# Residual adds moved ahead of the attention weights in VectorE's order of an output unit

## The chip, the cores and the metric

The kernel runs on all eight cores of one Trainium2 chip, without any exchange between them: each core computes half of one of the four sequences (32 blocks of 128 rows, and up to four blocks of overlap ahead of them). A time is the device time of the slowest core, in microseconds. The profile shows one execution; its page and the views of its trace are of the slowest core, core 3, unless another is named.

## The reference

Each of four layers adds to x the output projection of two groups of heads, both computed from one input projection of the normalised rows:

```python
h = _rmsnorm(x, norm_g[l])
q, k, v, g_a, z_u, z_v, g_b = jnp.split(jnp.einsum('bsd,de->bse', h, w_in[l]), cuts, axis=-1)
q, k = _rmsnorm(q per head, q_norm[l]), _rmsnorm(k per head, k_norm[l])
attn = _swa_gqa_sinks(q, k, v, sinks[l], slopes) * jax.nn.silu(g_a)
sgu = _chunked_sgu(gelu(z_u), gelu(z_v), w_s[l], b_s[l]) * jax.nn.silu(g_b)
x = x + jnp.einsum('bse,ed->bsd', jnp.concatenate([attn, sgu], axis=-1), w_out[l])
```

The attention looks at the 128 positions up to its own, in blocks of 128 queries against the block before and the block itself. A score is reduced by slope times distance before the exponential, which the kernel does after it: it multiplies the exponential by a table of weights, exp(-slope x distance), zero outside the window.

## The kernel before

A layer is cut into tiles of four (some of three) row blocks; over the four layers there are 35 tiles. For one tile the stages follow one another: the projections z_u, z_v and gate b with the chunk mixing (which leaves the second half of the mixed rows in `m_zu`), then k, v and q, gate a, then the **output stage**, which does two things at once, and last the rest of the output projection, over `m_ga`.

In the output stage the attention is computed in units: a unit is one row block and one of two groups of heads, so a tile of four blocks has eight, a tile of three has six (268 units in the run). Between them stand pieces of the output projection over `m_zu`, made by the generator `slot_gen`: a piece is eight matmuls into one PSUM bank and one VectorE add of that bank into the residual rows `m_xr`. Each turn of the loop over units puts the following into the program:

- `att_OL` (line 606): on TensorE, eight matmuls with the weighted exponentials `m_pT`, over v (`m_vv`) and over ones (`m_ones_bf`), for unit i
- `unit_S`: on TensorE, four score matmuls (`m_zvq`, `m_kT`) for unit i+2
- `att_post` (line 621): on ScalarE the logarithm and exponential of the sums (`m_tf`), on VectorE one product into `m_tf`, on POOL one product into `m_ga`, for unit i
- `unit_E`, which calls `att_E` (line 589): on ScalarE four exponentials from PSUM to `m_ex`, on VectorE four products of `m_ex` and the table `m_wgt` into `m_pT`, for unit i+2. In the unit whose previous block may lie ahead of the sequence, two of the four have another form, with the flag `m_hv`
- two pieces of the output projection (`next(os_slots)` twice): 16 matmuls on TensorE, two adds on VectorE

Every engine runs its own instructions in the order in which they were put down, and waits by semaphores for what it reads or overwrites. A turn takes eight PSUM banks in rotation, two for `att_OL`, four for the scores, two for the pieces, so each piece overwrites the bank of the piece one unit earlier, once that has been added to `m_xr`. There are four `m_ex` buffers and eight `m_pT`.

Weights come as 1 MB slots (`m_wslot`), of which there are four, loaded three ahead from `scr`, a copy in bf16. In the tiles of four blocks of layers 0 to 2 (except the very first tile) that copy is made for the next layer: loads of `w_in` and `w_out` into `m_cst`, a cast on ScalarE into `m_cb`, a store to `scr`. No such step begins in the output stage. In the first tile of all the weights are cast on their way to the slots, one half by VectorE, one by ScalarE. Line 270 records operations of ScalarE, VectorE and POOL, line 279 matmuls, line 282 transposes, line 285 DMAs.

Of the kernel before, what the change touches and what calls it, by code (L numbers as in the profile page):

```python
# [132 lines left out]
NH = 4  # L133
# [41 lines left out]
def _main(nc, A, DEPTH, NOWN):  # L175
    S = Sched(nc)
    MUL, ADD = ALU.mult, ALU.add
    with ExitStack() as st:
        def sb(name, shape, dt):
            return st.enter_context(nc.sbuf_tensor("m_" + name, shape, dt))  # L180
# [7 lines left out]
        hv = sb("hv", [128, 1], F32)  # L188
# [18 lines left out]
        ex = [sb("ex%d" % i, [128, T], BF16) for i in range(4)]  # L207
        pT = [sb("pT%d" % i, [128, T], BF16) for i in range(8)]
# [8 lines left out]
        wgt4 = wgt[:, :].rearrange("p (h m n) -> p h m n", h=4, m=2)  # L217

        B = Buf
        Bcm, Bidb, Bones, Besk, Bqkg, Bkgn, Bhv, BgB, Bbias, BwsT, Bwgt = [B(n) for n in  # L220
            "cm idb ones esk qkg kgn hv gB bias wsT wgt".split()]
# [13 lines left out]
        Bex = [B("ex%d" % i) for i in range(4)]  # L235
        BpT = [B("pT%d" % i) for i in range(8)]
# [8 lines left out]
        def bank(b):  # L245
            return pp[b // 2][:, (b % 2) * 512:(b % 2) * 512 + 512]
# [17 lines left out]
        def turn(key, n=2):  # L264
            u = rot[key] % n
            rot[key] += 1
            return u

        def OP(eng, method, reads, writes, **kw):
            S.op(eng, lambda e: getattr(e, method)(**kw), reads=reads, writes=writes)  # L270

        def ACT(reads, writes, out, in_, func, **kw):
            OP("act", "activation", reads, writes, out=out, in_=in_, func=func, **kw)

        def TT(eng, reads, writes, out, in0, in1, op):
            OP(eng, "tensor_tensor", reads, writes, out=out, in0=in0, in1=in1, op=op)
# [145 lines left out]
        def next_w():  # L422
            i = wst["used"]
            wst["used"] += 1
            ahead = i + 1 if i < D0 else i + 3
            while wst["issued"] <= min(ahead, len(wq) - 1):
                k = wst["issued"]
                if direct(k):
                    direct_cast()
                else:  # L430
                    issue(k)
                wst["issued"] += 1
            if i >= D0:
                conv_tick()
            return slot_of(i)
# [87 lines left out]
        def proj_A(s, slots):  # L523
            b = nextpair()
            pv = pp[b // 2][:, :].rearrange("p (n f) -> p n f", n=4)
            w = wslot[s][:, :].rearrange("p (kc n) -> p kc n", kc=16)
            for i, n in enumerate(slots):
                for kc in range(16):
                    MM([Bws[s], BhT[n]], [PB[b + i // 2]], pv[:, i, :], hT[:, kc, n * 128:n * 128 + 128], w[:, kc, :],
                       kc == 0, kc == 15)  # L530
            return b

        def head_norm(b, nb):

            u = turn("q")
            pb = [PB[b], PB[b + 1]] if nb > 2 else [PB[b]]
            src = pp[b // 2][:, 0:nb * 256]
            ACT(pb, [Bsqf], out=sqf[:, 0:nb * 256], in_=src, func=AF.Square)
            OP("dve", "tensor_reduce", [Bsqf], [Bqs[u]], out=qs[u][:, 0:nb * 4],
               in_=sqf[:, 0:nb * 256].rearrange("p (h d) -> p h d", d=64), axis=mybir.AxisListType.X, op=ADD)  # L540
            ACT([Bqs[u]], [Bqs[u]], out=qs[u][:, 0:nb * 4], in_=qs[u][:, 0:nb * 4], func=AF.Ln, scale=1.0 / 64, bias=EPS)
            ACT([Bqs[u]], [Bqs[u]], out=qs[u][:, 0:nb * 4], in_=qs[u][:, 0:nb * 4], func=AF.Exp, scale=-0.5)
            TT("dve", pb + [Bqs[u]], [Bqn[u]], out=qn[u][:, 0:nb, :].rearrange("p n (h d) -> p (n h) d", d=64),
               in0=src.rearrange("p (h d) -> p h d", d=64),
               in1=qs[u][:, 0:nb * 4].unsqueeze(2).to_broadcast([128, nb * 4, 64]), op=MUL)
            return u

        def head_T(u, nb, l, gq, koff):

            b = nextbank()  # L550
            w = nb * 128
            for c in range(2):
                for n in range(nb):
                    TR([Bqn[u], Bidb], [PB[b]], bank16(b)[:, c * w + n * 128:c * w + n * 128 + 128],
                       qn[u][:, n, c * 128:c * 128 + 128], idb[:, :])
            src = bank16(b)[:, 0:2 * w].rearrange("p (c t) -> p c t", c=2)
            if gq is None:
                OP("dve", "tensor_copy", [PB[b]], [BkT], out=kT[:, :, koff:koff + w], in_=src)
            else:
                OP("dve", "tensor_scalar", [PB[b], Bqkg], Bz[2 * gq:2 * gq + 2], out=qT[:, 2 * gq:2 * gq + 2, 0:w], in0=src,  # L560
                   scalar1=qkg[:, l:l + 1], scalar2=None, op0=MUL)
# [16 lines left out]
        def att_S(n, jj):  # L578
            banks = [None] * 4
            for m in range(2):  # L580
                for hf in range(2):
                    rows = slice(64 * hf, 64 * hf + 64)
                    b = nextbank()
                    MM([BkT] + Bz[4 * jj:4 * jj + 4], [PB[b]], bank(b), kT[rows, jj, (n + m) * 128:(n + m + 1) * 128],
                       qT[rows, 4 * jj:4 * jj + 4, n * 128:(n + 1) * 128], True, True)
                    banks[2 * hf + m] = b
            return banks

        def att_E(n, jj, banks, masked):
            idx = [None] * 4  # L590
            for m in range(2):
                for hf in range(2):
                    h = 2 * jj + hf
                    b = banks[2 * hf + m]
                    u = rot["ex"] % 4
                    w = turn("ex", 8)
                    ACT([PB[b]], [Bex[u]], out=ex[u][:, :], in_=bank(b), func=AF.Exp, scale=0.125)
                    if masked and m == 0:
                        OP("dve", "scalar_tensor_tensor", [Bex[u], Bhv, Bwgt], [BpT[w]], out=pT[w][:, :], in0=ex[u][:, :],
                           scalar=hv[:, 0:1], in1=wgt4[:, h, m, :], op0=MUL, op1=MUL)  # L600
                    else:
                        TT("dve", [Bex[u], Bwgt], [BpT[w]], out=pT[w][:, :], in0=ex[u][:, :], in1=wgt4[:, h, m, :], op=MUL)
                    idx[2 * hf + m] = w
            return idx

        def att_OL(n, jj, idx):
            bO, bL = nextbank(), nextbank()
# [61 lines left out]
        def tile(l, ti, b0, nb, last, prev):  # L669
# [23 lines left out]
            for g in range(4):  # L693
                s = next_w()
                for cc in range(2):
                    j = 2 * g + cc
                    b = proj_B(s, cc, nb)
                    u = turn("g")
# [7 lines left out]
                    for half in range(2):  # L706
                        rows = slice(64 * half, 64 * half + 64)
                        TT("dve", [PB[bp], PB[bp + 1], Bbias], [Btf[u2]],
                           out=tf[u2][rows, 0:cols].rearrange("p (n t) -> p n t", n=nb),
                           in0=pv[rows, 0:nb, half * 128:half * 128 + 128],  # L710
                           in1=bias[rows, j, :].unsqueeze(1).to_broadcast([64, nb, 128]), op=ADD)
# [10 lines left out]
            E = {}  # L722

            def unit_S(i):
                n, jj = units[i]
                return att_S(n, jj)

            def unit_E(i, banks):
                n, jj = units[i]
                E[i] = att_E(n, jj, banks, b0 + n == NH)  # L730

            s = next_w()
            u = head_norm(proj_A(s, blocks), nb)
# [5 lines left out]
            for gq in range(4):  # L739
                s = next_w()  # L740
                u = head_norm(proj_A(s, blocks), nb)
                if gq == 3:
                    unit_E(0, unit_S(0))
                if held is not None:
                    head_T(held[0], nb, l, held[1], 0)
                held = (u, gq)
                if gq in (0, 2):
                    prep_b()
# [23 lines left out]

            os_slots = slot_gen(G_OS, zu, lambda e, n: Bzu[e])
            conv["on"] = False
            unit_E(1, unit_S(1))
            next(os_slots)
            next(os_slots)
            for i, (n, jj) in enumerate(units):
                mm = att_OL(n, jj, E[i])
                ahead = unit_S(i + 2) if i + 2 < len(units) else None  # L780
                att_post(l, n, jj, mm)
                if ahead is not None:
                    unit_E(i + 2, ahead)
                if i + 1 < len(units):
                    next(os_slots)
                    next(os_slots)
            for _ in os_slots:
                pass
            conv["on"] = conv_here
# [10 lines left out]
            step = max(1, (4 * nb - 3) // max(1, nprep))  # L800
# [105 lines left out]
```

How the kernel before makes its waits and increments, by code:

```python
                def body(eng):  # L97
                    waited = {}
                    for op in self.ops[ename]:
                        need = {}
                        for d in op.deps:
                            if d.is_dma:
                                s, v = dsem[d.sem_key], d.sem_val
                            else:
                                s, v = esem[d.eng], d.milestone
                            kk = id(s)
                            if waited.get(kk, 0) >= v:
                                continue
                            if kk not in need or need[kk][1] < v:
                                need[kk] = (s, v)
                        for kk, (s, v) in need.items():
                            eng.wait_ge(s, v)
                            waited[kk] = v
                        inst = op.fn(eng)
                        if op.is_dma:
                            inst.then_inc(dsem[op.sem_key], 16)
                        elif op.needs_inc:
                            inst.then_inc(esem[ename], 1)
                    if ename == "sp":
                        for k, cnt in self.dma_count.items():
                            eng.wait_ge(dsem[k], 16 * cnt)
```

## Time and profile before

| what | value |
|---|---|
| time, median of 3 runs | 8907.55 us (8310.77 to 9176.82) |
| profiled execution, time | 8373.95 us |
| its span, core 3 (slowest) | 8372.2 us |
| spans of the eight cores | 8282.1 to 8372.2 us |
| TensorE busy | 7929.5 us (95%) |
| VectorE busy | 2917.3 us (35%) |
| ScalarE busy | 3182.3 us (38%) |
| POOL busy | 653.4 us (8%) |
| moved by DMA | 1903.09 MB, mean 227 GB/s |

Engines: PE is TensorE's matmuls, DVE is VectorE, ACT is ScalarE, POOL is GpSimd. The last column in brackets of a timeline row is the idle time of the engine ahead of it and what ended that. The granted clock of TensorE is given as a share of its full 2.4 GHz.

### The profile page before, as it was taken

How to read it: one execution, taken by the hardware profiler on the slowest of the kernel's cores; microseconds unless marked ns; L12 is line 12 of the kernel's file. 1: busy time of each engine (PE TensorE's matmuls, PEld its weight loads, DVE VectorE, ACT ScalarE, POOL GpSimd, SP SyncE). 2: the span in 40 equal slices, each digit the busy share in tenths (PEclk: the TensorE clock that was granted, in tenths of full speed). 3: DMA queues.
4: the chain of work that ended last, by engine and by line, in shares of the span. 5: the costliest groups of instructions: out<-in, count | busy, mean ns of one | idle time of the engine just before them, and what ended most of it. 6: DMA issues, size and time to landing. Idle time of an engine off the chain costs nothing.

```text
span 8372.2 us, 141002 instructions; the slowest of 8 cores (8282.1 to 8372.2 us)
## 1 busy us (share of the span) xinstructions
PE 7929.5 (95%) x51492; PEld 4724.5 (56%) x51492; DVE 2917.3 (35%) x4025; ACT 3182.3 (38%) x5200; POOL 653.4 (8%) x614
## 2 busy tenths in 40 slices
PE   4699999999999999999999999999989999999999
PEld 2355555555566556655556655555545556566554
DVE  1333333432333433333333333343233343333323
ACT  2333444443333433344433334443334333333332
POOL 0000000000000000000000000000000000000000
PEclk8899999999999999999999999999999999999988
DMA  7887777778666678878777677777877545555443
GB/s 235 263 278 237 254 241 232 240 246 248 219 236 245 229 239 269 259 236 255 232 224 248 221 247 249 244 227 239 269 217 230 179 176 183 195 202 197 173 161 120
DMA packets 537250, 1903.09 MB, mean 227 GB/s; under 512 B 34432, under 2 KB 292608, under 8 KB 348416
## 3 DMA queue, kind: packets, MB, share of 16 engines
q1 hardware_dynamic: 536576, 1894.07, 69.3%
q8 instruction: 426, 6.98, 0.3%
q14 instruction: 248, 2.03, 0.1%
HBM read 1627.61 MB, written 266.34 MB: 226 GB/s over the span
## 4 chain that ended last, share of the span: by engine, by line
PE 78%; DMA 11%; SPq 4%; DVE 2%; ACT 2%; issue 2%; ACTq 0%; DVEq 0%; POOL 0%; POOLq 0%
PE pp L279 76%; DMA m_wslot<-scr 6%; DMA scr<-m_cb 4%; SPq L285 4%; PE pp L282 2%; DMA scr<-m_wslot 1%; DVE m_xr L270 1%; DVE m_pT L270 1%; ACT m_tf L270 0%; ACT m_ex L270 0%; DMA m_gB<-norm_g 0%; DVE m_hb L270 0%; ACT m_hb L270 0%; DVE m_qs L270 0%; DMA m_esk<-sinks 0%
## 5 line engine op out<-in xcount | busy, mean ns | idle before, releaser
L279 PE MATMUL pp<-m_hT,m_wslot 128*128 128x512 bf16 (+1 forms) x13440 | 2902.6, 375 | 160.6 <-ACT m_gbs L270 70.6
L279 PE MATMUL pp<-m_wslot,m_hT 128*128 128x256 bf16 x21568 | 2440.3, 276 | 110.8 <-DMA m_wslot<-scr 46.3
L279 PEld LDWEIGHTS pp<-m_wslot,m_hT 128*128 128x128 bf16 x21568 | 2129.2, 99 | 393.9 <-issue 120.1
L279 PEld LDWEIGHTS pp<-m_hT,m_wslot 128*128 128x128 bf16 x13440 | 1321.2, 99 | 1609.6 <-issue 305.1
L270 DVE TENSOR_TENSOR m_tf<-pp,m_bias 64x512 f32<-64x512 f32 (+1 forms) x560 | 372.6, 665 | 2441.7 <-PE pp L279 2380.3
L279 PE MATMUL pp<-m_wslot,m_zu 128*128 128x512 bf16 x4288 | 986.7, 384 | 93.5 <-DVE m_xr L270 89.6
L279 PE MATMUL pp<-m_wslot,m_ga 128*128 128x512 bf16 x4288 | 966.9, 383 | 5.0 <-ACT m_wslot L270 4.2
L270 DVE TENSOR_TENSOR m_pT<-m_ex,m_wgt 128x512 bf16<-128x512 bf16 x1056 | 565.3, 577 | 755.1 <-ACT m_ex L270 744.2
L270 DVE TENSOR_TENSOR m_xr<-m_xr,pp 128x512 f32<-128x512 f32 x1072 | 692.9, 680 | 280.9 <-PE pp L279 280.5
L279 PEld LDWEIGHTS pp<-m_wslot,m_zu 128*128 128x128 bf16 x4288 | 402.4, 98 | 667.6 <-issue 253.4
L279 PEld LDWEIGHTS pp<-m_wslot,m_ga 128*128 128x128 bf16 x4288 | 414.1, 99 | 495.8 <-issue 58.8
L270 POOL TENSOR_TENSOR m_zu<-m_tf,m_gbs 128x512 bf16<-128x512 f32 (+1 forms) x280 | 311.3, 1113 | 3952.2 <-DVE m_tf L270 3506.6
L270 POOL TENSOR_TENSOR m_ga<-m_tf,m_ga 128x512 bf16<-128x512 f32 x268 | 320.8, 1197 | 3730.4 <-ACT m_ex L270 2066.6
L270 ACT ACTIVATE m_cb<-m_cst 128x2048 bf16<-128x2048 f32 (+1 forms) x228 | 353.6, 1551 | 628.4 <-DMA scr<-m_cb 621.2
L270 ACT ACTIVATE m_tf<-pp,m_esk 128x128 f32<-128x128 f32 x1072 | 395.0, 368 | 417.8 <-PE pp L279 295.4
L270 ACT ACTIVATE m_ex<-pp 128x512 bf16<-128x512 f32 x1072 | 547.6, 596 | 0.4
L270 ACT ACTIVATE m_sqf<-pp 128x1024 f32<-128x1024 f32 (+2 forms) x179 | 174.1, 972 | 709.9 <-PE pp L279 709.5
L270 DVE SCALAR_TENSOR_TENSOR m_hb<-m_xs,m_stt,m_gB 128x2048 bf16<-128x2048 f32 x138 | 324.5, 2352 | 331.3 <-ACT m_stt L270 310.5
L270 DVE TENSOR_REDUCE m_qs<-m_sqf 128x16 f32<-128x1024 f32 (+2 forms) x179 | 207.0, 1156 | 630.6 <-ACT m_sqf L270 629.6
L270 ACT ACTIVATE m_gbs<-pp 128x512 bf16<-128x512 f32 (+1 forms) x280 | 160.3, 578 | 633.4 <-PE pp L279 632.7
L270 ACT ACTIVATE m_hT<-pp 128x1024 bf16<-128x1024 bf16 x276 | 282.3, 1023 | 281.0 <-PE pp L282 264.0
L270 ACT ACT_TABLE_LOAD x176 | 225.8, 1283 | 376.8 <-PE pp L279 319.3
(47 smaller groups left out, 3349.6 us busy)
## 6 DMA issues: line engine op xcount, KB each, us to landing
m_wslot<-scr SPq DMA_DIRECT2D x1028, 1024.0 KB, 8.6
x_scr<-m_xr SPq DMA_DIRECT2D x102, 1024.0 KB, 15.6
m_xs<-x_scr SPq DMA_DIRECT2D x102, 1024.0 KB, 6.7
m_xr<-x_scr SPq DMA_DIRECT2D x99, 1024.0 KB, 13.8
m_cst<-w_in SPq DMA_DIRECT2D x98, 1024.0 KB, 13.7
scr<-m_cb SPq DMA_DIRECT2D x180, 512.0 KB, 11.2
m_cst<-w_in SPq DMA_DIRECT2D x112, 512.0 KB, 12.3
m_xs<-x SPq DMA_DIRECT2D x32, 1024.0 KB, 7.1
```

Source lines behind the costliest of these rows:

```text
L270: S.op(eng, lambda e: getattr(e, method)(**kw), reads=reads, writes=writes)
L279: S.op("pe", lambda e: e.matmul(out, lhsT=lhsT, rhs=rhs, start=start, stop=stop), reads=reads, writes=writes)
L282: S.op("pe", lambda e: e.transpose(out=out, in_=in_, identity=identity), reads=reads, writes=writes)
L285: S.dma(lambda e: e.dma_start(**kw), reads=reads, writes=writes, key=key, waw=waw, eng=eng, chain=chain)
```

## The change

`att_E` now puts down only the four exponentials on ScalarE, and returns a function `step(k)` that puts down the products of one half: `step(0)` the two for the previous block's keys, `step(1)` the two for the block's own. The new function `two_slots` puts down a piece of the output projection, then `step(0)`, another piece, then `step(1)`. Ahead of the stage, for unit 0, both steps follow the exponentials at once, as before.

```diff
         def att_E(n, jj, banks, masked):
-            idx = [None] * 4
+            idx, todo = [None] * 4, []
+
+            def weigh(u, w, h, m):
+                if masked and m == 0:
+                    OP("dve", "scalar_tensor_tensor", [Bex[u], Bhv, Bwgt], [BpT[w]], ...)
+                else:
+                    TT("dve", [Bex[u], Bwgt], [BpT[w]], ...)
+
             for m in range(2):
                 for hf in range(2):
...
                     ACT([PB[b]], [Bex[u]], out=ex[u][:, :], in_=bank(b), func=AF.Exp, scale=0.125)
-                    if masked and m == 0:
...
+                    todo.append((u, w, 2 * jj + hf, m))
                     idx[2 * hf + m] = w
-            return idx
+
+            def step(k):
+                for t in todo[2 * k:2 * k + 2]:
+                    weigh(*t)
+            return idx, step
...
-            unit_E(1, unit_S(1))
-            next(os_slots)
-            next(os_slots)
+            def two_slots(step):
+                for k in range(2):
+                    next(os_slots)
+                    if step is not None:
+                        step(k)
+
+            two_slots(unit_E(1, unit_S(1)))
             for i, (n, jj) in enumerate(units):
                 mm = att_OL(n, jj, E[i])
                 ahead = unit_S(i + 2) if i + 2 < len(units) else None
                 att_post(l, n, jj, mm)
-                if ahead is not None:
-                    unit_E(i + 2, ahead)
+                step = unit_E(i + 2, ahead) if ahead is not None else None
                 if i + 1 < len(units):
-                    next(os_slots)
-                    next(os_slots)
+                    two_slots(step)
```

VectorE in the output stage of a tile behind the first, from the second unit's product on; `m_xr<-m_xr,pp` is an add of a piece, `m_tf<-pp,m_tf` the product of `att_post`. Before:

```order
L270 TENSOR_TENSOR m_tf<-pp,m_tf 128x512
L270 TENSOR_TENSOR m_pT<-m_ex,m_wgt 128x512 x4
L270 TENSOR_TENSOR m_xr<-m_xr,pp 128x512 x2
L270 TENSOR_TENSOR m_tf<-pp,m_tf 128x512
L270 TENSOR_TENSOR m_pT<-m_ex,m_wgt 128x512 x4
L270 TENSOR_TENSOR m_xr<-m_xr,pp 128x512 x2
```

And with the change:

```order
L270 TENSOR_TENSOR m_tf<-pp,m_tf 128x512
L270 TENSOR_TENSOR m_xr<-m_xr,pp 128x512
L270 TENSOR_TENSOR m_pT<-m_ex,m_wgt 128x512 x2
L270 TENSOR_TENSOR m_xr<-m_xr,pp 128x512
L270 TENSOR_TENSOR m_pT<-m_ex,m_wgt 128x512 x2
L270 TENSOR_TENSOR m_tf<-pp,m_tf 128x512
```

The two adds of a turn now stand ahead of the products, the second one between the two pairs. The rows of TensorE are the same in both programs.

VectorE in the very first tile, where a weight cast stands between two units, with buffer numbers. Before:

```order
L270 SCALAR_TENSOR_TENSOR m_pT5<-m_ex1,m_hv,m_wgt 128x512
L270 TENSOR_TENSOR m_pT6<-m_ex2,m_wgt 128x512
L270 TENSOR_TENSOR m_pT7<-m_ex3,m_wgt 128x512
L270 CAST m_wslot0<-m_cst0 128x2048
L270 TENSOR_TENSOR m_xr0<-m_xr0,pp0 128x512
L270 TENSOR_TENSOR m_xr1<-m_xr1,pp0 128x512
```

And with the change:

```order
L270 CAST m_wslot0<-m_cst0 128x2048
L270 TENSOR_TENSOR m_xr0<-m_xr0,pp0 128x512
L270 SCALAR_TENSOR_TENSOR m_pT4<-m_ex0,m_hv,m_wgt 128x512
L270 SCALAR_TENSOR_TENSOR m_pT5<-m_ex1,m_hv,m_wgt 128x512
L270 TENSOR_TENSOR m_xr1<-m_xr1,pp0 128x512
L270 TENSOR_TENSOR m_pT6<-m_ex2,m_wgt 128x512
```

The cast, which belongs to the first piece's weight slot, stands ahead of the products now, where it stood behind them.

## Rows read from the trace of the kernel before

**Rows 1.** The page: busy time by engine, and the chain by engine.
```profile
PE 7929.5 (95%) x51492; PEld 4724.5 (56%) x51492; DVE 2917.3 (35%) x4025; ACT 3182.3 (38%) x5200; POOL 653.4 (8%) x614
...
PE 78%; DMA 11%; SPq 4%; DVE 2%; ACT 2%; issue 2%; ACTq 0%; DVEq 0%; POOL 0%; POOLq 0%
```

**Rows 2.** Waits of TensorE, whole span: us in total, times, longest us.
```profile
PE pp L279 <- DVE m_xr L270: 89.6, 105, 1.8
PE pp L279 <- ACT m_gbs L270: 85.0, 15, 20.8
PE pp L279 <- DMA m_wslot<-scr: 59.3, 31, 10.6
```

**Rows 3.** The same view from 6400 to 7850 us, six tiles.
```profile
PE pp L279 <- DVE m_xr L270: 16.5, 18, 1.5
```

**Rows 4.** Timeline of two output units: start us, us, engine, operation, idle before.
```profile
7289.12 0.62 PE L279 MATMUL pp<-m_pT,m_vv 128*64 128x512 bf16 x4
...
7294.20 0.62 PE L279 MATMUL pp<-m_pT,m_vv 128*64 128x512 bf16 x4
...
7295.82 1.27 DVE L270 TENSOR_TENSOR m_xr<-m_xr,pp 128x512 f32<-128x512 f32 x2
...
7296.64 3.61 PE L279 MATMUL pp<-m_wslot,m_zu 128*128 128x512 bf16 x16 [0.84 <-DVE m_xr L270]
...
7297.82 2.04 ACT L270 ACTIVATE m_ex<-pp 128x512 bf16<-128x512 f32 x4
7298.09 0.69 DVE L270 TENSOR_TENSOR m_tf<-pp,m_tf 128x512 f32<-128x512 f32 x1 [1.00 <-ACT m_tf L270]
7298.70 2.38 DVE L270 TENSOR_TENSOR m_pT<-m_ex,m_wgt 128x512 bf16<-128x512 bf16 x4
7298.92 1.20 POOL L270 TENSOR_TENSOR m_ga<-m_tf,m_ga 128x512 bf16<-128x512 f32 x1 [3.98 <-DVE m_tf L270]
7300.18 0.62 PE L279 MATMUL pp<-m_pT,m_vv 128*64 128x512 bf16 x4
...
7301.00 1.27 DVE L270 TENSOR_TENSOR m_xr<-m_xr,pp 128x512 f32<-128x512 f32 x2
...
7301.82 3.61 PE L279 MATMUL pp<-m_wslot,m_zu 128*128 128x512 bf16 x16
...
7305.37 0.62 PE L279 MATMUL pp<-m_pT,m_vv 128*64 128x512 bf16 x4
```

**Rows 5.** VectorE by tile, m_xr and m_pT: duration ns min/median/max, first and last start.
```profile
L270 DVE TENSOR_TENSOR m_xr<-m_xr,pp x1072: 670/679/690, 387.6 to 8365.5; 128x512 f32<-128x512 f32 x179
...
L270 DVE TENSOR_TENSOR m_pT<-m_ex,m_wgt x1056: 408/416/1395, 335.6 to 8325.4; 128x512 bf16<-128x512 bf16 x176
L270 DVE SCALAR_TENSOR_TENSOR m_pT<-m_ex,m_hv,m_wgt x16: 739/748/1650, 397.4 to 6603.4; 128x512 bf16<-128x512 bf16 x16
```

**Rows 6.** Span and mean granted clock: core 3 and the two dies.
```profile
core 3: 8372.2 us, clock 0.974
...
die 0 (median of its cores): 8345.4 us, clock 0.973
die 1 (median of its cores): 8293.7 us, clock 0.983
```

**Rows 7.** Windows: engines' busy us, granted clock, DMA share, GB/s; core 3, then core 0.
```profile
7600.00:7890.00 290.00, 287.38 (x1906) 175.48 (x1905) 86.75 (x119) 92.41 (x158) 20.55 (x19) 1.00 0.58 207
7900.00:8368.00 468.00, 465.28 (x2490) 249.74 (x2488) 153.66 (x217) 132.89 (x246) 35.34 (x33) 0.81 0.37 135
...
400.00:800.00 400.00, 393.72 (x2270) 219.65 (x2269) 129.10 (x177) 155.26 (x235) 29.93 (x26) 0.88 0.77 239
```

**Rows 8.** Timeline of core 3, unit starts in the stretch at 0.81.
```profile
8009.46 0.72 PE L279 MATMUL pp<-m_pT,m_vv 128*64 128x512 bf16 x4
...
8015.57 0.72 PE L279 MATMUL pp<-m_pT,m_vv 128*64 128x512 bf16 x4
```

More of the change, by code:

```diff
@@ L589, in att_E @@
         def att_E(n, jj, banks, masked):
-            idx = [None] * 4
+            idx, todo = [None] * 4, []
+            def weigh(u, w, h, m):
+                if masked and m == 0:
+                    OP("dve", "scalar_tensor_tensor", [Bex[u], Bhv, Bwgt], [BpT[w]], out=pT[w][:, :], in0=ex[u][:, :],
+                       scalar=hv[:, 0:1], in1=wgt4[:, h, m, :], op0=MUL, op1=MUL)
+                else:
+                    TT("dve", [Bex[u], Bwgt], [BpT[w]], out=pT[w][:, :], in0=ex[u][:, :], in1=wgt4[:, h, m, :], op=MUL)
             for m in range(2):
                 for hf in range(2):
-                    h = 2 * jj + hf
                     b = banks[2 * hf + m]
@@ L597, in att_E @@
                     ACT([PB[b]], [Bex[u]], out=ex[u][:, :], in_=bank(b), func=AF.Exp, scale=0.125)
-                    if masked and m == 0:
[L599 to L602, printed above, removed]
+                    todo.append((u, w, 2 * jj + hf, m))
                     idx[2 * hf + m] = w
-            return idx
+            def step(k):
+                for t in todo[2 * k:2 * k + 2]:
+                    weigh(*t)
+            return idx, step
         def att_OL(n, jj, idx):
@@ L729, in unit_E @@
                 n, jj = units[i]
-                E[i] = att_E(n, jj, banks, b0 + n == NH)
+                E[i], step = att_E(n, jj, banks, b0 + n == NH)
+                return step
             s = next_w()
@@ L742, in tile @@
                 if gq == 3:
-                    unit_E(0, unit_S(0))
+                    step = unit_E(0, unit_S(0))
+                    step(0)
+                    step(1)
                 if held is not None:
```

## The prediction

> **What bounds the kernel now.** I read four views in this order: the page's busy shares and chain, the table of who waited for whom on TensorE, the timeline of one output stage, and the granted clock. [rows 1] show TensorE busy 95% of the 8372.2 us and holding 78% of the chain; VectorE (35%) and ScalarE (38%) have time to spare, so they cost only where TensorE stands still for them. [rows 2] list that standing still: one kind of wait is for a VectorE add into m_xr, 89.6 us in 105 waits. With 35 tiles in the program that is three per tile. [rows 3] show the same in a part of the run in which no weights are converted: 18 waits in six tiles, 16.5 us, 0.92 us each.
>
> [rows 4] show how one arises, two units of the output stage in a row. A unit begins on TensorE with the m_pT by m_vv matmuls, then come its sums, the scores of the unit after next, and sixteen matmuls over m_zu, eight for each of two row blocks. Unit starts lie at 7289.12, 7294.20, 7300.18 and 7305.37: 5.08, 5.98 and 5.19 us. The 5.98 holds a stop of 0.84 us until an add has emptied the bank that the m_zu matmuls overwrite. The adds of the unit before (started 7295.82) stood behind four m_pT products, and those behind ScalarE's exponentials. In the next unit the add comes at 7301.00, just before it is needed (7301.82), because the stop itself gave it time; hence every second unit stops. The loop that limits is two units long: exponentials, four products, add, the next m_zu matmuls, then the start after them.
>
> **The change.** No operation is added or removed: 1072 adds, 1072 products, 1072 exponentials as before, and TensorE's order is the same. Only VectorE's order in a unit moves: the first add stands ahead of the first two products, the second between the two pairs. No DMA moves, and SP's and POOL's queues are as they were.
>
> *Removed wait.* Count from a unit's start, by [rows 4]: m_tf's product starts 3.89 us in (7298.09 against 7294.20) and takes 0.69, so VectorE is free at 4.58. The first eight m_zu matmuls end at about 1.64 + 1.8 = 3.44. So the first add runs from 4.58 to 5.26 (0.68 us, [rows 5]). Its bank is wanted again at 5.08 + 1.64 = 6.72: 1.5 us early, where it was 0.84 late. The wait goes.
>
> *New order behind it.* The first two products start at 5.26. A row makes me price them dearly: four products take 2.38 us at 7298.70 while POOL is at work from 7298.92 for 1.20, against 0.41 us for one undisturbed [rows 4, 5]. POOL ends 5.92 us into the unit, so I let both products run behind that: 5.92 + 2 x 0.41 = 6.8. The second add follows, to 7.5, wanted at 8.5; the second pair of products to 8.3, wanted by TensorE at 2 x 5.08 = 10.16. The next m_tf product becomes ready at 5.08 + 3.89 = 8.97 and finds VectorE free. What queues behind an add that waits for TensorE is thus two products with 1.8 us in hand. The one masked unit in some tiles has two products of 0.75 instead of 0.41: 0.7 later, just inside 8.97. All of this is hidden while TensorE's unit is 5.08 us or longer; without that cover each microsecond of it would show in 268 units.
>
> *Size of the gain.* From below it is the waits alone, 89.6 us [rows 2]. From above it is a pair of units brought from 11.17 (7294.20 to 7305.37) to 2 x 5.08 = 10.16, 1.01 us, times 105: 106 us. I take 96, since the second unit of a pair also loses part of its extra 0.1 and some pairs stop twice for less.
>
> *Given back.* In 20 tiles (four blocks, layers 0 to 2, not the first) weights are converted beside the matmuls, and TensorE also waits on DMA 59.3 us in 31 places and on ScalarE's m_gbs 85.0 us [rows 2]. If transfers set the pace there, an earlier end of the output stage only means a longer wait later: between 0 and 20 x 3 x 0.96 = 58 us. Those waits average 1.9 us for DMA and no conversion starts in the output stage, so that its queue can drain; I take 6. In the very first tile VectorE's weight casts now stand ahead of the products; TensorE needs those weights one step later anyway, so at most the 1.64 us ahead of a unit's m_zu matmuls are lost, three times: 0 to 5 us, I take 2.
>
> Sum: -96 + 6 + 2 = -88. The profiled execution took 8373.95, so 8373.95 - 88 = **8286 us**. That execution is 6.0% under the median of the three runs shown (8907.55) and 0.8% above the lowest (8310.77). By the bounds (-106 to -96 + 58 + 5 = -33) this case reaches from 8268 to 8341.
>
> **Clock.** The granted clock is not 1.0 (2.4 GHz) everywhere. Die 0 has a mean of 0.973, die 1 of 0.983 [rows 6]. Core 3, the slowest, runs the last 468 us at 0.81, between the two levels, while TensorE is busy 465.28 us of it; core 0 has such a stretch near its start, with 0.88 from 400 to 800 us [rows 7]. At 0.81 the wait is gone already: unit starts at 8009.46 and 8015.57 are 6.11 us apart without a stop [rows 8], since a unit stretched by the clock leaves VectorE time. So the change is worth nothing there. Core 3 lost 468 x 0.19 = 89 us to it; at full clock throughout the execution would be 8373.95 - 89 = 8285 before, and 8285 - 95 = 8190 after.
>
> **Rivals.** (1) *The measured runs spend longer at 0.81* (0.22). For it: 8907.55 and 9176.82 lie far above the profiled time of the same program. Against 8285 they would hold 622/0.19 = 3.3 ms and 892/0.19 = 4.7 ms of it, 37% and 51% of the run, which leaves 63% and 49% of the 96 us: about 8850 and 9130. Against it: the profiled execution had 0.47 ms. In most of this (0.16) the kernel before runs so as well, and the difference between the two stays within 2%. The Trainium skill (TensorE: Matmul & The Clock Gate, "Seeing it yourself") states that a die falls to 13/16 of its clock while three or more of its cores run dense matmuls. By that rule, with eight cores in step, the whole run would be at 0.81, 8285/0.81 = 10.2 ms, and the gain nil. The trace agrees with the level and not with that length: 0.47 ms on core 3, so the measurement decides.
> (2) *The change itself lengthens those stretches*: slower (0.06, out of the 0.22). TensorE's busy share in the output stage rises from 5.08/5.58 to nearly 1, on all eight cores. At 0.19 us lost per us, slower by over 2% is 8541 us, and (8541 - 8190)/0.19 = 1.8 ms at 0.81 decides, four times what core 3 had. Against it: right before the stretch TensorE was busy 287.38 of 290 us at 1.00 [rows 7], so a high share alone did not lower the clock.
> (3) *No such stretch in the measured runs* (0.10): 8190 to 8268, up to 2.2% under the profiled time: faster.
> (4) *Given back to the transfers* (0.08): if all 20 converting tiles lose their gain, 8373.95 - 96 + 58 = 8336, and 8325 to 8341 about it.
> (5) *The wait only moves* (0.04): the products end too late for ScalarE's next exponentials, whose buffers they free. Those begin 5.08 + 3.62 = 8.70 us into the unit (7297.82 against 7294.20 [rows 4]), and the first product would have to end 2 us later than reckoned. Then 8374.
> The forecast itself has 0.56.
>
> **The numbers.** Two per cent is about what a measurement of this kernel tells from no change, and 88 us is 1.05%. So within 2%: 0.56 + 0.16 + 0.08 + 0.04 = 0.84; faster by more: 0.10; slower: 0.06. The range takes in 8190 below and reaches into the longer stretches above; at 9040 it leaves out about one in ten there, with some 0.05 below it. The likeliest case's own range is 8268 to 8341.
>
> **What would show it.** In the changed profile TensorE's wait for m_xr should fall from 89.6 us to under 8, output units should all be 5.0 to 5.2 us apart at full clock, the two adds should stand apart by a pair of products, and the products' mean should not rise above 0.58 us. The DMA and m_gbs waits may grow by 10 us together. I am wrong if m_xr waits remain, if waits for m_pT or m_tf appear on TensorE, or if the waits for weights grow by 50 us.

## The result, and the profile after

The changed kernel is faster by about one per cent: the ratio of its time to the time before is **0.989, 95% interval 0.9861 to 0.9919**. The profiled execution took 8224.09 us against 8373.95. The median of five runs is 8968.63 us (8219.17 to 9542.45), that of the kernel before 8907.55 (8310.77 to 9371.91); three runs of each took 8900 us or more (the changed kernel's with a die at 0.82 to 0.90 of the clock on average), and the ratio leaves those out.

Where the 150 us between the two profiled executions come from is read first from spans and clock. The slowest core and the two dies (die 0 is cores 0 to 3, die 1 is cores 4 to 7), by the view of the cores:

```profile
core 7: 8222.5 us, clock 0.982
die 0 (median of its cores): 8177.7 us, clock 0.983
die 1 (median of its cores): 8203.1 us, clock 0.982
```

In [rows 6] die 0 had 0.973 and 8345.4 us, die 1 0.983 and 8293.7 us. Now both have the clock that only die 1 had. The last stretch of the run, in windows (PE, PEld, DVE, ACT and POOL busy, then granted clock, DMA share, GB/s), is at 1.00 throughout, where [rows 7] had 468 us at 0.81:

```profile
7600.00:7890.00 290.00, 289.83 (x2011) 183.97 (x2009) 110.41 (x144) 98.26 (x174) 24.92 (x25) 1.00 0.51 182
7900.00:8218.00 318.00, 314.28 (x1933) 172.12 (x1931) 117.51 (x182) 112.31 (x210) 28.45 (x26) 1.00 0.44 159
```

So the 150 us are not all the change's. Against die 1 of before, which had no such stretch, it is 91 to 116: 8293.7 to 8203.1 or 8177.7. The page's busy times and chain, to be held against [rows 1]:

```profile
PE 7857.8 (96%) x51492; PEld 4702.2 (57%) x51492; DVE 2855.0 (35%) x4025; ACT 3182.4 (39%) x5200; POOL 645.4 (8%) x614
...
PE 82%; DMA 11%; SPq 3%; ACT 2%; issue 1%; DVE 1%; ACTq 0%; DVEq 0%; POOL 0%; POOLq 0%
```

The instruction counts are the same. VectorE is busy for 62 us less although it does the same work, and its share of the chain falls from 2% to 1%. TensorE's waits (us in total, times, longest):

```profile
PE pp L279 <- ACT m_wslot L270: 96.3, 16, 32.6
PE pp L279 <- ACT m_gbs L270: 93.0, 16, 16.1
PE pp L279 <- DMA m_wslot<-scr: 58.8, 26, 14.7
...
PE pp L279 <- DVE m_xr L270: 4.0, 1, 4.0
```

The m_xr wait of [rows 2] is gone, 89.6 us in 105 waits to one of 4.0. The m_gbs and DMA rows are about what they were (85.0 and 59.3), and so is the first row, weights that ScalarE casts in the first tile (102.4 on core 3 before). The timeline of one unit and the start of the next two (start us, us, engine, operation, and in brackets the idle time before), which answers to [rows 4]:

```profile
7237.39 0.62 PE L279 MATMUL pp<-m_pT,m_vv 128*64 128x512 bf16 x4
...
7238.92 3.63 PE L279 MATMUL pp<-m_wslot,m_zu 128*128 128x512 bf16 x16
...
7241.01 2.04 ACT L270 ACTIVATE m_ex<-pp 128x512 bf16<-128x512 f32 x4
7241.28 0.69 DVE L270 TENSOR_TENSOR m_tf<-pp,m_tf 128x512 f32<-128x512 f32 x1 [1.33 <-ACT m_tf L270]
7241.88 0.68 DVE L270 TENSOR_TENSOR m_xr<-m_xr,pp 128x512 f32<-128x512 f32 x1
7242.11 1.16 POOL L270 TENSOR_TENSOR m_ga<-m_tf,m_ga 128x512 bf16<-128x512 f32 x1 [4.05 <-DVE m_tf L270]
7242.47 0.62 PE L279 MATMUL pp<-m_pT,m_vv 128*64 128x512 bf16 x4
7242.48 1.41 DVE L270 TENSOR_TENSOR m_pT<-m_ex,m_wgt 128x512 bf16<-128x512 bf16 x2
...
7243.81 0.67 DVE L270 TENSOR_TENSOR m_xr<-m_xr,pp 128x512 f32<-128x512 f32 x1
...
7244.00 3.63 PE L279 MATMUL pp<-m_wslot,m_zu 128*128 128x512 bf16 x16
7244.41 0.74 DVE L270 TENSOR_TENSOR m_pT<-m_ex,m_wgt 128x512 bf16<-128x512 bf16 x2
...
7247.56 0.62 PE L279 MATMUL pp<-m_pT,m_vv 128*64 128x512 bf16 x4
```

Starts at 7237.39, 7242.47 and 7247.56 are 5.08 and 5.09 us apart, and none of these matmul rows has an idle time in brackets. The first add ends at 7242.56, 5.17 us into the unit, 1.4 us before its bank is overwritten (7244.00); the second ends 7.09 us in. Only the first pair of products meets POOL (1.41 us for two, against 0.74 for the second pair). Over the run, the 233 distances between consecutive unit starts inside a tile sum to 1282 to 1286 us on cores 4 to 7 before (mean clock 0.983) and to 1175 to 1183 us on the eight cores now: at full clock the output stage is some 104 us shorter. Of the 233 on core 7 now, 192 are 5.1 us to a tenth and 35 are 4.5, one for each tile, where a turn has no scores left to compute.

### The profile page after: what moved, and what is told of

The parts are those of the page before. It is cut to its first block, busy times and chain, and to the rows that moved or that the text cites. A ratio compares the mean times of both kernels' runs of the same rounds, so it can differ in the third digit from the quotient of the medians.

```text
span 8222.5 us, 140142 instructions; the slowest of 8 cores (8169.5 to 8222.5 us)
## 1 busy us (share of the span) xinstructions
PE 7857.8 (96%) x51492; PEld 4702.2 (57%) x51492; DVE 2855.0 (35%) x4025; ACT 3182.4 (39%) x5200; POOL 645.4 (8%) x614
## 4 chain that ended last, share of the span: by engine, by line
PE 82%; DMA 11%; SPq 3%; ACT 2%; issue 1%; DVE 1%; ACTq 0%; DVEq 0%; POOL 0%; POOLq 0%
PE pp L279 79%; DMA m_wslot<-scr 5%; DMA scr<-m_cb 4%; SPq L285 3%; PE pp L282 2%; DMA scr<-m_wslot 2%; DMA m_esk<-sinks 0%; DVE m_qs L270 0%; ACT m_hb L270 0%; ACT m_wslot L270 0%; ACT m_sqf L270 0%; DVE m_hb L270 0%; DMA m_cst<-w_in 0%; ACT m_ex L270 0%; ACT m_cb L270 0%
## 5 line engine op out<-in xcount | busy, mean ns | idle before, releaser
L279 PE MATMUL pp<-m_hT,m_wslot 128*128 128x512 bf16 (+1 forms) x13440 | 2885.7, 373 | 164.9 <-ACT m_gbs L270 75.2
L279 PE MATMUL pp<-m_wslot,m_hT 128*128 128x256 bf16 x21568 | 2421.4, 275 | 117.2 <-DMA m_wslot<-scr 48.6
L279 PEld LDWEIGHTS pp<-m_wslot,m_hT 128*128 128x128 bf16 x21568 | 2120.0, 99 | 391.1 <-issue 126.5
L279 PEld LDWEIGHTS pp<-m_hT,m_wslot 128*128 128x128 bf16 x13440 | 1317.9, 99 | 1600.9 <-issue 238.7
L270 DVE TENSOR_TENSOR m_tf<-pp,m_bias 64x512 f32<-64x512 f32 (+1 forms) x560 | 372.7, 665 | 2432.0 <-PE pp L279 2384.0
L270 DVE TENSOR_TENSOR m_xr<-m_xr,pp 128x512 f32<-128x512 f32 x1072 | 710.7, 680 | 1015.7 <-PE pp L279 1015.4
L279 PE MATMUL pp<-m_wslot,m_zu 128*128 128x512 bf16 x4288 | 976.0, 381 | 4.2 <-DVE m_xr L270 4.0
L279 PE MATMUL pp<-m_wslot,m_ga 128*128 128x512 bf16 x4288 | 958.1, 380 | 7.0 <-ACT m_wslot L270 6.9
L279 PEld LDWEIGHTS pp<-m_wslot,m_zu 128*128 128x128 bf16 x4288 | 398.5, 98 | 563.0 <-issue 122.7
L279 PEld LDWEIGHTS pp<-m_wslot,m_ga 128*128 128x128 bf16 x4288 | 411.8, 98 | 491.6 <-issue 28.0
L270 POOL TENSOR_TENSOR m_zu<-m_tf,m_gbs 128x512 bf16<-128x512 f32 (+1 forms) x280 | 311.2, 1113 | 3938.8 <-DVE m_tf L270 3489.0
L270 ACT ACTIVATE m_cb<-m_cst 128x2048 bf16<-128x2048 f32 (+1 forms) x228 | 353.6, 1551 | 649.7 <-DMA scr<-m_cb 639.7
L270 POOL TENSOR_TENSOR m_ga<-m_tf,m_ga 128x512 bf16<-128x512 f32 x268 | 312.9, 1167 | 3606.9 <-ACT m_ex L270 2081.8
L270 ACT ACTIVATE m_ex<-pp 128x512 bf16<-128x512 f32 x1072 | 547.8, 596 | 0.4
L270 DVE TENSOR_TENSOR m_pT<-m_ex,m_wgt 128x512 bf16<-128x512 bf16 x1056 | 521.3, 535 | 9.7 <-ACT m_ex L270 9.4
L270 ACT ACTIVATE m_tf<-pp,m_esk 128x128 f32<-128x128 f32 x1072 | 395.1, 369 | 313.2 <-PE pp L279 181.8
L270 ACT ACTIVATE m_sqf<-pp 128x1024 f32<-128x1024 f32 (+2 forms) x179 | 174.1, 972 | 704.0 <-PE pp L279 703.9
L270 DVE SCALAR_TENSOR_TENSOR m_hb<-m_xs,m_stt,m_gB 128x2048 bf16<-128x2048 f32 x138 | 324.5, 2351 | 321.2 <-ACT m_stt L270 306.0
L270 DVE TENSOR_REDUCE m_qs<-m_sqf 128x16 f32<-128x1024 f32 (+2 forms) x179 | 207.0, 1156 | 626.9 <-ACT m_sqf L270 626.2
L270 ACT ACTIVATE m_gbs<-pp 128x512 bf16<-128x512 f32 (+1 forms) x280 | 160.2, 578 | 627.8 <-PE pp L279 627.3
L270 ACT ACTIVATE m_hT<-pp 128x1024 bf16<-128x1024 bf16 x276 | 282.3, 1023 | 275.0 <-PE pp L282 257.8
L270 ACT ACTIVATE m_zu<-pp 128x512 bf16<-128x512 f32 (+1 forms) x280 | 161.1, 579 | 535.8 <-PE pp L279 535.3
```

The lines of the kernel that those rows point to most:

```text
L279: S.op("pe", lambda e: e.matmul(out, lhsT=lhsT, rhs=rhs, start=start, stop=stop), reads=reads, writes=writes)
```

## The experiments

Below, "full-clock span" is the median span of those dies, over all runs of a kernel, whose mean granted clock was 0.982 or more; for one kernel on one chip these dies lie within 27 us of each other. For the kernel before it was 8275.5 us on the first chip of the experiments and 8275.4 on the second. Where a heading does not name the kernel before, the edit is to the changed kernel.

**The change again**, on the second chip, as are the second run of both adds ahead and the last two experiments. No edit.

> The changed kernel again, beside both_ahead on one chip. Theory: 0.987 to 0.991 of before; output units 5.08 us apart; m_xr waits under 8 us.

Full-clock span 8176.0 us, 99 us or 1.20% less than before. m_xr waits on core 0: 3.0 us. As expected.

**The first add alone ahead of the products.**

```diff
-                for k in range(2):
-                    next(os_slots)
-                    if step is not None:
-                        step(k)
+                next(os_slots)
+                if step is not None:
+                    step(0)
+                    step(1)
+                next(os_slots)
```

> Order on VectorE per turn: first add, all four products, second add. Theory (only the add's place ahead of the products that wait for ScalarE counts): first add ends 5.2 us into a unit, the four products end at about 7.2, the second add at 7.8, wanted at 8.5; no wait for m_xr (under 8 us in all), units 5.08 us apart, time 0.985 to 0.993 of before, as with the whole change. Rival (the split into halves is needed, since the second bank is freed too late behind four products): 0.3 to 0.7 us of stop in every second unit, 30 to 70 us of m_xr waits, ratio 0.993 to 0.997.

Full-clock span 8166.0 us, 109 us less than before, and the waits for m_xr on core 0 are

```profile
PE pp L279 <- DVE m_xr L270: 5.5, 3, 4.6
```

The split into halves is not needed; moving one add does it all (the 10 us beside the change are within the spread of the dies). The rival falls.

**Both adds ahead of the products**, twice, on two chips.

```diff
-                for k in range(2):
-                    next(os_slots)
-                    if step is not None:
-                        step(k)
+                next(os_slots)
+                next(os_slots)
+                if step is not None:
+                    step(0)
+                    step(1)
```

> Order on VectorE per turn: both adds, then all four products. Theory: second add starts when TensorE has ended the second piece, 5.3 us into the unit, ends at 6.0; POOL's product has ended by then (5.7), so four products take 1.4 us instead of 2.2 and end at 7.4, wanted at 10.16; no m_xr wait, units 5.08 us apart, ratio 0.985 to 0.993; mean of a product about 0.42 us instead of 0.535. Rival (products held behind an add that waits for TensorE come too late for ScalarE or TensorE): waits for m_pT on TensorE or longer waits of ScalarE for m_ex, units over 5.2 us, ratio above 0.993.

> Both adds ahead of the four products, beside the change. Theory (units are bound by TensorE at 5.08 us in both, so VectorE's saved 0.6 us per unit is worth nothing): equal to the change within 0.3%. Rival (VectorE's and POOL's shorter turn also helps elsewhere): 0.3 to 0.6% faster than the change.

Full-clock spans 8175.9 and 8171.2 us; on the second chip the ratio was 0.9878 (0.9841 to 0.9914). The products now run behind POOL, all four in 1.42 us, in the timeline of core 0:

```profile
7173.16 0.69 DVE L270 TENSOR_TENSOR m_tf<-pp,m_tf 128x512 f32<-128x512 f32 x1 [1.67 <-ACT m_tf L270]
7173.77 0.68 DVE L270 TENSOR_TENSOR m_xr<-m_xr,pp 128x512 f32<-128x512 f32 x1
7173.99 1.16 POOL L270 TENSOR_TENSOR m_ga<-m_tf,m_ga 128x512 bf16<-128x512 f32 x1 [77.06 <-ACT m_ex L270]
...
7174.61 0.69 DVE L270 TENSOR_TENSOR m_xr<-m_xr,pp 128x512 f32<-128x512 f32 x1 [0.16 <-PE pp L279]
...
7175.21 1.42 DVE L270 TENSOR_TENSOR m_pT<-m_ex,m_wgt 128x512 bf16<-128x512 bf16 x4
```

VectorE waits 0.16 us for the second piece, and on core 0 its products take 419 ns on average, those of the change 534 to 536. Beside the change (8176.0) it gains nothing that can be told, 5 us: units are 5.08 us apart in both, so time saved on VectorE has no taker. Of the orders tried this one has the shortest products; no order tried beats the change by more than the spread of the dies.

**One pair of products ahead of each add.**

```diff
-                    next(os_slots)
-                    if step is not None:
-                        step(k)
+                    if step is not None:
+                        step(k)
+                    next(os_slots)
```

> Order on VectorE per turn: a pair of products, first add, the other pair, second add. Theory: the pair meets POOL and ends at about 5.9 us, the first add runs from 5.8 to 6.5, wanted at 6.7 less some 0.2 us for the signal: at the edge, stops of 0 to 0.15 us, m_xr waits 0 to 20 us, ratio 0.986 to 0.993. Rival (any product ahead of the adds brings the whole stop back, since ScalarE's exponentials set it): 0.6 to 0.9 us in every second unit, 60 to 95 us, ratio 0.996 to 1.

Full-clock span 8206.7 us, 69 us less than before: two thirds of the gain. The waits on core 0, and the place in its timeline:

```profile
PE pp L279 <- DVE m_xr L270: 29.4, 83, 3.4
```

```profile
7220.62 0.62 PE L279 MATMUL pp<-m_pT,m_vv 128*64 128x512 bf16 x4
...
7225.05 1.71 DVE L270 TENSOR_TENSOR m_pT<-m_ex,m_wgt 128x512 bf16<-128x512 bf16 x2
7225.28 1.20 POOL L270 TENSOR_TENSOR m_ga<-m_tf,m_ga 128x512 bf16<-128x512 f32 x1 [77.00 <-ACT m_ex L270]
...
7226.69 0.67 DVE L270 TENSOR_TENSOR m_xr<-m_xr,pp 128x512 f32<-128x512 f32 x1
...
7227.61 3.61 PE L279 MATMUL pp<-m_wslot,m_zu 128*128 128x512 bf16 x16 [0.32 <-DVE m_xr L270]
```

Stops of 0.35 us on average where I had expected at most 0.15: the pair takes 1.71 us beside POOL, so the add ends 6.74 us into its unit (7227.36 against 7220.62) where I had reckoned 6.5, and 0.25 us pass from there to the matmul. The theory holds, since a later add makes a longer stop: an end at 5.17 us with the change makes none, at 6.74 here 0.32, and at 7.37 in [rows 4] (7296.49 against 7289.12) 0.84.

**The kernel before without POOL's gate product.** It leaves out the multiplication of the attention half by the gate.

```diff
-            TT("pool", [Btf[u], Bga[jj][n]], [Bga[jj][n]], out=dst, ...)
```

> The kernel before, with POOL's product with gate a left out of the output stage (its result is then missing from the attention half). The order on VectorE is the old one. Theory: POOL's 1.2 us hold the second product, 0.87 us longer than undisturbed; without it the four products end at about 6.1 us, bound by the last exponential (5.7), and the first add at 6.7, where it is wanted: m_xr waits fall from 90 to 0 to 20 us though no order has changed; ratio 0.986 to 0.993. Rival (ScalarE's exponentials alone hold the products back, POOL does not matter): m_xr waits stay at 80 to 100 us, ratio 0.998 to 1.002.

Ratio 0.9922 (0.9893 to 0.9951), full-clock span 8213.8 us. The waits on core 0, its unmasked products (min/median/max ns), and one unit's exponentials and products:

```profile
PE pp L279 <- DVE m_xr L270: 37.1, 97, 1.1
```

```profile
L270 DVE TENSOR_TENSOR m_pT<-m_ex,m_wgt x1056: 415/425/427, 321.4 to 8170.9; 128x512 bf16<-128x512 bf16 x176
```

```profile
7219.68 2.04 ACT L270 ACTIVATE m_ex<-pp 128x512 bf16<-128x512 f32 x4
...
7220.48 1.83 DVE L270 TENSOR_TENSOR m_pT<-m_ex,m_wgt 128x512 bf16<-128x512 bf16 x4
```

No unmasked product is longer than 427 ns, where [rows 5] had up to 1395. So POOL's part of the stop is shown: without it 37 of 95 us are left on that core, with VectorE's order unchanged. Less went than expected (37 us against at most 20 remaining). In the unit shown the products are still held by ScalarE: the fourth exponential ends at 7221.72, and the four products take 1.83 us, where they take 1.42 with both adds ahead of them, behind all four exponentials. The Trainium skill (SBUF — State Buffer, "SBUF: two separate sides") says that VectorE with two SBUF inputs and a GpSimd instruction that reads SBUF take a shared port pair in turn, one blocking the other for a whole instruction; the maximum falling from 1395 to 427 ns agrees.

**The kernel before with a fifth product ahead of the adds.** The product goes to a new buffer that nobody reads. The added lines shift the helpers' line numbers by two (L281 is L279 of before, L272 is L270), here and in the last experiment.

```diff
...
                     idx[2 * hf + m] = w
+            d = turn("d", 2)
+            TT("dve", [Bex[u], Bwgt], [Bdm[d]], out=dm[d][:, :], in0=ex[u][:, :], in1=wgt4[:, h, 1, :], op=MUL)
             return idx
```

> The kernel before with a fifth product per unit (of the last m_ex, into a buffer nobody reads) between the four products and the adds. Theory (the add's place in VectorE's queue makes the stop): the add is 0.34 us later, so each pair of units takes 0.34 us more, 11.5 instead of 11.17; some 105 pairs: 30 to 45 us more, m_xr waits 120 to 140 us. Rival (the stop is set by ScalarE or TensorE, VectorE's queue has room): time and waits as before, 85 to 110 us.

In its one run cores 0, 1, 6 and 7 were at 0.99 to 1.00 from 1000 to 4000 us and at 0.83 to 0.84 from 4500 us on; cores 2 to 5 were at 0.81 to 0.82 in the former stretch. So the former stretch of the four is compared with the same stretch of the kernel before. The waits on core 0 of before, then on core 0 here, then on core 3 here, at 0.81:

```profile
PE pp L279 <- DVE m_xr L270: 33.1, 39, 1.5
```

```profile
PE pp L281 <- DVE m_xr L272: 49.2, 46, 2.0
```

```profile
PE pp L281 <- DVE m_xr L272: 2.8, 10, 0.7
```

On the four cores the waits grow by 10 to 16 us in some 39 pairs of units, and the 85 unit distances of the stretch, 461 to 463 us before, grow by 10 to 14 us, 0.26 to 0.36 us for each pair. Carried to 105 pairs that is an estimate of 28 to 38 us, against the 30 to 45 expected. The direction and the place agree, and most or all of the added 0.34 us shows. At 0.81 the stop is all but absent even with the fifth product: 2.4 to 3.7 us on cores 2 to 5.

**The change with every product done twice.**

```diff
...
                 for t in todo[2 * k:2 * k + 2]:
                     weigh(*t)
+                    u, h, d = t[0], t[2], turn("d", 2)
+                    TT("dve", [Bex[u], Bwgt], [Bdm[d]], out=dm[d][:, :], in0=ex[u][:, :], in1=wgt4[:, h, 1, :], op=MUL)
```

> The changed kernel with every product done twice in the output stage (the second into a buffer nobody reads), 4 x 0.34 us more on VectorE per unit. Theory: VectorE's turn, from m_tf's product at 3.89 us to the last product at 9.1, is 5.2 us, just over TensorE's 5.08; units 5.1 to 5.3 us apart, 10 to 45 us over the change: some 1.2 us of doubled work per unit are hidden. Rival (what queues behind the second add is exposed): each doubled product shows, 1.3 us in 193 units, 250 us or 3% over the change.

Full-clock span 8166.6 us: no loss at all, so the rival falls, and my own 10 to 45 us were too many. Timeline of core 0:

```profile
7173.05 0.41 DVE L272 TENSOR_TENSOR m_dm<-m_ex,m_wgt 128x512 bf16<-128x512 bf16 x1
7173.39 0.68 DVE L272 TENSOR_TENSOR m_tf<-pp,m_tf 128x512 f32<-128x512 f32 x1
7173.99 0.67 DVE L272 TENSOR_TENSOR m_xr<-m_xr,pp 128x512 f32<-128x512 f32 x1
...
7174.53 0.62 PE L281 MATMUL pp<-m_pT,m_vv 128*64 128x512 bf16 x4
...
7178.51 0.68 DVE L272 TENSOR_TENSOR m_tf<-pp,m_tf 128x512 f32<-128x512 f32 x1
...
7179.62 0.62 PE L281 MATMUL pp<-m_pT,m_vv 128*64 128x512 bf16 x4
```

VectorE has no idle time left (m_tf's product starts without one), its turn is 5.12 us, and TensorE still starts units 5.09 us apart. The late m_tf product does not stop it either: it ends at 7174.07, before the next unit begins at 7174.53 and overwrites the bank that it reads. The change thus leaves VectorE some 1.3 us of room in each unit.

## Why the prediction was wrong, point by point

The mechanism was right and the sum nearly so: -88 us or 1.05% predicted, 1.1% measured (0.989), 99 us at full clock. What was wrong stands in three steps.

- **The sign.** The failed step is "Two per cent is about what a measurement of this kernel tells from no change", from which 0.84 went to no change. The runs showed in its place a ratio of 0.989 with an interval of 0.9861 to 0.9919, plus or minus 0.3%: they tell a change of one per cent from none. The sum of 1.05% is more than three times that, so the step should have put most of the chance on faster: the wide spread of the three runs (866 us) says nothing on how well runs at the same clock agree (8219.17 and 8224.09).
- **The time, 8286.** The sum was taken from an execution that by its own estimate had lost 89 us to the stretch at 0.81, and the changed one had no such stretch. So the profiled execution, with 8224, fell into the case with a chance of 0.10, "no such stretch" (8190 to 8268), while the median of the runs, 8968.63, fell into the other clock case (8850 to 9130), for which the range had been stretched. Which case an execution meets is luck as far as the prediction goes. Its two figures for full clock throughout, 8285 before and 8190 after, were near: 8275 and 8176 in the experiments. Whether the change makes such stretches longer (0.06) was not tested; that the profiled execution had none does not settle it.
- **The size.** At full clock the output stage lost 104 us, near the upper end of "89.6 to 106", where I took 96: nearly every unit with scores came to 5.08 us, also the second of each pair. The 89.6 was low because core 3 has no m_xr wait at all in its last 468 us, at 0.81; cores 4 to 7 had 96.7 to 110.4 us in 109 to 111 waits. Of the 104, 99 us arrive in the span. The term "given back" was 6 + 2, and 104 - 99 is 5, but this agreement is of small differences; TensorE's waits for m_gbs and for weights were 227 us on average over the cores before, 234 in the profiled execution after and 215 in the change again, so they did not visibly grow. Whether the 5 us are returned transfers stays open, and no run shows the 2 us for the first tile.

Two small steps were reckoned wrong without bearing on the sum: 5.92 + 2 x 0.41 is 6.74, not 6.8, and the masked pair at 8.3 + 0.7 = 9.0 is not inside 8.97.

The rest went as written. The add was reckoned to end at 5.26 us and ended at 5.17; the second at 7.5, and ended at 7.09; the second pair at 8.3, and ended at 7.76. POOL was priced against both products of the first pair and holds one. The rival in which the wait only moves came out false: m_pT and m_tf waits on TensorE stay under 10 us together on each core. That the change is worth nothing at 0.81 was not tested by a run of its own; but the kernel before has no m_xr wait in that stretch, with a fifth product it is 2.4 to 3.7 us in 3000 us at 0.81 to 0.82, and in the second run of both adds ahead, whose profile has die 0 at 0.84 on average, units there lie 6.11 us apart at the median, as [rows 8] show for the kernel before.

Of the 0.84 us stop itself the runs now tell two parts: what stands ahead of the add (a product pair moved behind it leaves 0.35 us), and POOL's hold on one product (without it 0.38 us). Either alone gives about two thirds of the gain, and the add's place gives all.

## What to carry to other kernels

On an in-order engine that both empties accumulators and prepares later operands, put the operation that frees what the bound engine overwrites next ahead of work that is due a whole turn later; one such move was worth as much here as the full reordering. A stop that shows in every second turn pointed here to a loop two turns long: its price was the pair's length less two undisturbed turns. When a sum is over a hundredth and runs at the same clock agree to a few thousandths, forecast its sign, and take the clock's share of the profiled time out of the base first.

## What the runs showed of the hardware

- A VectorE product of two bf16 operands in SBUF takes 0.41 us alone and up to 1.40 us when POOL's product is at work; one that was held ended 0.28 us after POOL's (7226.76 and 7226.48 with a pair ahead of the add). An add that reads a PSUM bank keeps its 0.67 to 0.69 us beside it (7241.88 in the profile after).
- From the end of an add to the matmul that overwrites its bank 0.15 to 0.25 us pass (in [rows 4] 7296.49, which is 7295.82 and the 0.67 of the first add, to 7296.64; 7227.36 to 7227.61 with a pair ahead of the add).
